# Second layer's output projection: the halves of a turned block split at the end of a step, behind the next block's norm

**Profile.** How to read it: one execution, slowest core, us unless ns; L and a number is a source line. 1 busy time by engine, 2 the same in 40 slices (tenths; PEclk the granted TensorE clock), 3 DMA queues, 4 the chain that set the end, 5 groups by cost and what they waited for, 6 DMA issues and landing times.

```text
span 2567.3 us, 31463 instructions
## 1 busy us (share of the span) xinstructions
PE 2416.3 (94%) x12119; PEld 1954.2 (76%) x12119; DVE 1507.7 (59%) x2557; ACT 933.1 (36%) x1704; POOL 690.5 (27%) x389
## 2 busy tenths in 40 slices
PE   7989988888999999999999989888989999999998
PEld 6667877776888777778887867666868888888886
DVE  2698888662676777762228127775466554544225
ACT  3556636661232322231112225654432233232112
POOL 2012210000224555442223210112124454442220
PEclk9999998898999999999999999998989999999999
DMA  5014542204314454544232210001222323233233
GB/s 163 17 50 142 195 154 82 94 17 156 115 62 136 146 162 153 170 152 179 93 113 83 90 33 26 25 17 66 89 92 66 99 66 94 87 124 123 99 107 115
DMA packets 216718, 260.01 MB, mean 101 GB/s; under 512 B 16349, under 2 KB 145901, under 8 KB 216569
## 3 DMA queue, kind: packets, MB, share of 16 engines
q1 hardware_dynamic: 216568, 258.00, 30.4%
HBM read 198.14 MB, written 59.82 MB: 100 GB/s over the span
## 4 chain that ended last, share of the span: by engine, by line
PE 75%; DVE 16%; ACT 3%; DMA 2%; issue 2%; POOL 1%; SPq 1%; POOLq 0%; DVEq 0%; ACTq 0%
PE bank L543 9%; PE bank L545 9%; PE bank L544 9%; PE bank L1858 8%; PE bank L1859 8%; PE bank L1860 8%; PE bank L519 5%; PE bank L520 5%; PE bank L521 5%; PE bank L1380 2%; DVE rest L2474 2%; DVE junk L1095 2%; DVE res L1315 1%; PE bank L562 1%; DVE score L1068 1%
## 5 line engine op out<-in xcount | busy, mean ns | idle before, releaser
L500 POOL TENSOR_TENSOR wl<-raw,wh 128x1024 fp32r<-128x1024 f32 x117 | 298.0, 2563 | 1368.3 <-ACT wh L483 1368.3
L543 PE MATMUL bank<-wh,yh 128*128 128x512 f32 x768 | 302.6, 394 | 3.5 <-POOL wl L500 1.7
L545 PE MATMUL bank<-wh,yl 128*128 128x512 f32 x768 | 300.7, 392 | 0.0
L544 PE MATMUL bank<-wl,yh 128*128 128x512 f32 x768 | 300.6, 391 | 0.0
L495 POOL TENSOR_TENSOR wl<-res,wh 128x512 fp32r<-128x512 f32 x144 | 198.3, 1399 | 149.0 <-ACT wh L480 125.5
L483 ACT ACTIVATE wh<-raw 128x1024 fp32r<-128x1024 f32 x117 | 122.8, 1056 | 307.0 <-PE bank L545 288.7
L1858 PE MATMUL bank<-yh,wh 128*128 128x512 f32 x576 | 225.7, 392 | 0.0
L1859 PE MATMUL bank<-yl,wh 128*128 128x512 f32 x576 | 224.5, 390 | 0.0
L1860 PE MATMUL bank<-yh,wl 128*128 128x512 f32 x576 | 224.4, 390 | 0.0
L495 POOL TENSOR_TENSOR wl<-raw,wh 128x512 fp32r<-128x512 f32 x108 | 157.5, 1472 | 228.6 <-ACT wh L480 228.6
L2057 DVE TENSOR_TENSOR res<-bank,res 128x512 f32<-128x512 f32 x96 | 64.9, 689 | 185.1 <-PE bank L545 185.1
(11 more groups left out here) (339 smaller groups left out, 5415.2 us busy)
## 6 DMA issues: line engine op xcount, KB each, us to landing
early<-in_w_cond SPq DMA_DIRECT2D x96, 256.0 KB, 3.1
raw<-in_w_gu SPq DMA_DIRECT2D x44, 512.0 KB, 4.1
raw<-in_w_down SPq DMA_DIRECT2D x44, 512.0 KB, 3.5
raw<-in_w_in SPq DMA_DIRECT2D x40, 512.0 KB, 4.2
qk_d<-res SPq DMA_DIRECT2D x36, 512.0 KB, 4.1
raw<-in_w_gate SPq DMA_DIRECT2D x22, 512.0 KB, 4.1
raw<-in_w_up SPq DMA_DIRECT2D x22, 512.0 KB, 4.3
res<-in_x SPq DMA_DIRECT2D x16, 512.0 KB, 8.7
```

What stands on the lines that cost most here:

```text
L500: pool.i.tensor_tensor(wl[n % NU][:, :], raw_of(u)[:, :], wh[n % NU][:, :].bitcast(F32), ALU.subtract).then_inc(*po.up(("wl", u)))
L543: pe.i.matmul(bank[:, 0:wide], xa, h[:, c:c + wide], start=k == 0, stop=False)
L544: pe.i.matmul(bank[:, 0:wide], xa, l[:, c:c + wide], start=False, stop=False)
L545: last = pe.i.matmul(bank[:, 0:wide], xb_, h[:, c:c + wide], start=False, stop=k == nk - 1)
```

**Starting point.**

| what | value |
|---|---|
| median of 3 runs | 2569.78 us (2563.57 to 2574.14) |
| the profiled execution's own time | 2569.09 us |
| its span | 2567.3 us |
| TensorE matmul busy | 2416.3 us (94%) |
| VectorE busy | 1507.7 us (59%) |
| ScalarE busy | 933.1 us (36%) |
| GpSimd busy | 690.5 us (27%) |
| chain that ended last | TensorE 75%, VectorE 16%, ScalarE 3% |

**Task.**

```python
mix = jnp.concatenate([attn, pool], axis=-1) @ w_out[l]
x = x + gate_m * rmsnorm(mix, g_mix_post[l])               # "x3"
h = rmsnorm(x, g_ffn_pre[l]) * (1.0 + scale_f) + shift_f   # "mod3"
f = (jax.nn.silu(h @ w_gate[l]) * (h @ w_up[l])) @ w_down[l]
```

**Patch.** In both engines' steps the work on the turned halves of block s-3 goes to the end of the step. On VectorE that moves blocks 2 to 5, which were done at the head of the step, behind x3 of block s-1, mod3 of block s-2 and the mean square of block s-1; blocks 0 and 1 go behind one small instruction, and block 6 stays. On ScalarE blocks 2 to 6 go from the head to the end, and blocks 0 and 1 go behind the second square and both roots.

```diff
@@ act_out2
             for s in range(10):
-                if s >= 5:
-                    act_turn("x3", s - 3, yh)
                 if s < 8:
                     act_out2_half(1, s)
                     act_square(("rms3", s), block(s), sq3[:, :])
-                if 3 <= s < 5:
-                    act_turn("x3", s - 3, yh)
                 if s == 2:
                     act_feed(out_units["w_out_2", 0][3])
                 if s == 5:
...
                     act_root(("rms3", s), 2)
                 if 1 <= s < 9:
                     act_root(("rms4", s - 1), 2)
+                if s >= 3:
+                    act_turn("x3", s - 3, yh)
@@ dve_out2
             for s in range(10):
-                if 5 <= s < 9:
-                    dve_turn("x3", s - 3, yh, yl)
                 if 1 <= s < 9:
                     tb = s - 1
                     src, x_ = block(tb), xb[tb % 4]
...
                     dve.i.tensor_tensor(x_[:, :], x_[:, :], sf[:, :], ALU.add).then_inc(*dv.up(("mod3", tb)))
-                if 3 <= s < 5 or s == 9:
-                    dve_turn("x3", s - 3, yh, yl)
                 if 1 <= s < 9:
                     dve_mean_square(("rms4", s - 1))
+                if s >= 3:
+                    dve_turn("x3", s - 3, yh, yl)
```

**Outcome.** Change in run time: -0.18%.

The changed kernel took 2563.57 us in the median, the kernel before 2567.70 (20 runs of each in turn; 2558.48 to 2568.82 against 2563.57 to 2574.14). The ratio is 0.9982, with a 95% interval of 0.9976 to 0.9989: 0.18% faster. That is 4.6 us of 2567.70 (the two medians alone differ by 4.13).

What follows compares the result with a forecast made beforehand. The prediction took TensorE to bound the kernel: 2 us lost and 6.5 gained, a net 4 to 5 us of 2570, gave 2566 us, with a range of 2560 to 2573.

Steps and rivals of the forecast that it cites:

- The norm of block 3 would be ready before the projection ends: VectorE's mod3 of block 3: ready near 1862 us, before the projection ends at 1864, so TensorE's 5.44 us wait goes at first.
- The gain there would be given back, with 2 us more: End of step 6: block 3 split near 1875 us, where the first feed-forward product had started at 1872.88; 2 us lost.
- The part of the bank and of the three weight copies: Block 3's second half needs block 2's bank, split only near 1867 us; ScalarE's second square stands behind copies ending near 1864.
- The late waits would go, 6.5 us with their clock: TensorE's waits for mod3 of blocks 5 and 6, 1.54 and 3.49 us, go, with about 1.5 us of lower clock.
- VectorE runs ahead from the first change on: After block 3's late split, VectorE was to run ahead of TensorE, removing the waits of 1.54 and 3.49 us.
- Slower through GpSimd: Step 6: GpSimd's work slows VectorE, block 3's split falls another 5 to 7 us later, ending at 2574 us; no separate chance.

**Why the prediction was right.**

**The main cause.** TensorE bounds the kernel, and in this stretch it waited for VectorE. VectorE itself had stood waiting for TensorE's turns (the transposes of a block, which ScalarE copies and VectorE then splits) at the head of its steps: 4.05 us for block 2 and 3.82 for block 4, with work at hand that needed nothing from those turns. With that wait at the end of the step, the next blocks' norms come first, and three of TensorE's four waits went: 5.44 us before the turn of block 3, 1.54 and 3.49 before those of blocks 5 and 6. The fourth, for block 3's split, grew with a wait for a bank ahead of it from 1.41 to 10.21 us. The stretch from the projection's second pass to the turn of block 7 fell from 85.14 to 80.92 us, 4.22 us, and the kernel by 0.18%, which is 4.6 us. The instructions are the same. The span of the profiled execution fell by 9.2 us, but 4.94 of that had come about before the first touched instruction.

**Forecast and size.** 2566 us was forecast from a time before of 2569.78, a net of 4 to 5 us; 4.6 came, against a time before that more runs put at 2567.70. The measured 2563.57 lies in the range of 2560 to 2573.

**The norm of block 3 would be ready before the projection ends.** It was: 1856.5 us in the trace after, with the turn at 1858.95, and the wait of 5.44 us was gone.

**The gain there would be given back, with 2 us more.** Right, and this is the step that a look at VectorE alone misses. The first feed-forward product started 54.01 us into the stretch against 51.23, 2.78 later. It needs block 3's split, which now stood behind x3 of block 5 and mod3 of block 4. With block 3 alone put back to the head of its step the product started at 47.14, the stretch took 75.04, and the kernel ran at 0.9959 of the time before (0.9947 to 0.9971), against 0.9982 for the change. So the place of that one block costs 5.9 us, more than the change brings. The prediction priced the give-back only against the kernel before, where it reads as 2 us.

**The part of the bank and of the three weight copies.** The prediction named first the bank of block 2, split late because ScalarE's square stood behind three weight copies. Both were there: the copies ended at 1858.85, the split began at 1861.03, and TensorE waited 2.23 us for the bank. The bank's part was wrong as a cause: with a fourth bank for the turned halves that wait vanished, the next one grew from 7.98 to 10.71 us, and the product still started 54.00 us into the stretch. What held the product was VectorE's order from block 2's split on. The copies' part stands in the trace: ScalarE waited 3.12 us for TensorE to release weight slots, block 4's square stood behind the three copies, and VectorE idled 3.58 us for that square before it split block 2 and began the next step. No run moved the copies, so what their place costs stays open.

**The late waits would go, 6.5 us with their clock.** They went: from the first feed-forward product to the turn of block 7 it took 1906.79 - 1872.88 = 33.91 us before and 1897.63 - 1870.72 = 26.91 after, 7.00 less, of which 5.03 are the two waits, and the rest, 1.97 where about 1.5 had been put, is taken for the clock (the turn after the second wait alone took 1.97 us before and 1.03 after). The cause given, that VectorE runs ahead from the first change on, was not needed: with only blocks 4 and 5 moved, TensorE waited as before at block 3 (5.44 us), yet of the late 5.0 us only 0.69 was left, and the kernel ran at 0.9976 (0.9965 to 0.9986). Moving only block 2 gave 0.998 (0.9971 to 0.999), with the late waits back at 1.56 and 3.48.

**The pieces nearly add up.** Of the stretch, moving block 2 alone saves 85.14 - 81.71 = 3.4 us, blocks 4 and 5 alone 85.14 - 79.11 = 6.0, all three 85.14 - 75.04 = 10.1, which is 0.7 more than the two parts; moving block 3 too gives 5.9 of it back: 4.2.

**Both engines had to change.** The prediction reasoned over VectorE and took ScalarE along. With ScalarE's order left as before, the stretch took 83.93 us in one trace, a gain of 1.2 instead of 4.2: ScalarE then stood 9.26 us for TensorE's turn of block 4, and VectorE 8.38 us for the square behind it.

**Slower through GpSimd.** That way to a slower kernel did not come about. VectorE's norm of block 3 was done about when GpSimd's three passes began, and these took 7.16 us instead of 9.60; one pass of VectorE, in x3 of block 5, still took 2.10 us against 1.28. The 2574 us named for that way does not follow from its terms: losses of 2 and of 5 to 7 us on 2570 make 2577 to 2579 if the 6.5 us of the late waits stay, and 2570.5 to 2572.5 if they go.

**What to carry to other kernels.**

In a staged loop over engines that work strictly in the order written, put first in a step what needs only earlier steps, and last what waits for the engine that the loop is meant to feed; do it on every engine of the loop, since one left as it was passes its wait on. Then look for the step where the fed engine has run out of other work: there the operand it stands for must go first again. Weight copies that wait for that engine in the middle of a step are waits of the same kind; moving them was not tried here. A wait that vanishes in a trace is not a gain until the next wait on the same engine has been read.

**What the runs showed of the hardware.**

In the first feed-forward product the time at the lower clock hardly depended on how long TensorE had waited. The product, 24 matmuls, took 8.00 us to the next turn in the kernel before (1872.88 to 1880.88), after waits of 5.44 and 1.41 us. In the changed kernel it took 7.90, after 2.23 and 7.98; the product behind it, at full clock, took 5.54 (1879.42 to 1884.96). With block 3's split put back to the head of its step it took 8.22 (1866.37 to 1874.59), although TensorE had waited only 2.23 and 1.41 us around four transposes. In each of the three the first 12 or 13 matmuls went at one in 0.43 us (the very first took longer), the later ones at one in 0.23. A single wait of 1.54 us, before the turn of block 5 in the kernel before, was another matter: the turn behind it took 1.09 us, near the 1.03 of a turn without a wait. In the trace after:

```profile
1875.15 0.62 PE L520 MATMUL bank<-yl,wh 128*128 128x512 f32 x1
1875.58 0.44 PE L521 MATMUL bank<-yh,wl 128*128 128x512 f32 x1
1875.85 0.39 PE L519 MATMUL bank<-yh,wh 128*128 128x512 f32 x1
1876.08 0.40 PE L520 MATMUL bank<-yl,wh 128*128 128x512 f32 x1
```

The granted clock was 0.50 of full speed from 1864 to 1875 us there, the lower of the two levels (1.2 of 2.4 GHz). So shortening these waits from 10.2 us to 3.6 won back no clock in that product, and by the 5.54 us of the next one 2.4 to 2.7 us of lower clock are left there; a kernel without either wait wasn't tried. The Trainium skill, "TensorE: Matmul & The Clock Gate", section "Wait — 56ns, not 53.3ns?", gives 426.7 ns from start to start at 1.2 GHz for 512 columns and 215.7 ns at 2.4 GHz. The trace agrees with the first at 0.43 us; at full clock this kernel's float32r matmuls started every 0.23 us (1875.85 to 1876.08), somewhat slower.
